# Moving and stretching the second top-16 choice of each token tile beside the one-hot work of a PEER expert kernel

### Which function is being tuned?

```python
def retrieve(xb):                                  # xb: a block of 128 tokens
    q = jnp.einsum('td,dhq->thq', xb, w_query)     # 8 heads
    q1, q2 = jnp.split(q, 2, axis=-1)
    s1 = jnp.einsum('thq,hkq->thk', q1, sub_keys[:, 0])
    s2 = jnp.einsum('thq,hkq->thk', q2, sub_keys[:, 1])
    v1, i1 = lax.top_k(s1, 16)                     # first choice, of 128 keys, twice
    v2, i2 = lax.top_k(s2, 16)
    cand = v1[..., :, None] + v2[..., None, :]     # 256 sums per head
    best, pos = lax.top_k(cand, 16)                # second choice
    eid = jnp.take_along_axis(i1*128 + i2, pos)    # expert numbers
    g = jax.nn.softmax(best, axis=-1)
    act = gelu(einsum('td,thkd->thk', xb, u_tab[eid]))
    return einsum('thk,thkd->td', g * act, v_tab[eid])
```

### What does the change do?

For groups 1 to 3 (`g > 0`) `AT_TOP` and `AT_HOT` get values of their own; group 0 keeps its values. Tile 0's second choice goes from blocks 38 to 45.2 to blocks 37.5 to 44.4, tile 1's from 48 to 60.1 to 45 to 56.6, tile 2's from 64 to 76.1 to 57 to 77.9, tile 3's from 80 to 92.1 to 79 to 95.5. The one-hot rows of every tile start 3.5 blocks later, at 50.5, 66.5, 82.5 and 98.5. In each of the five stages that treat eight heads one after the other, each head becomes a step of its own (for group 0 too), so that the work of the blocks can stand between the heads. No instruction is added or taken away.

```diff
-AT_TOP = lambda k, x: (38, 48, 64, 80)[k] + (1.3 if k == 0 else 2.2) * x
-AT_HOT = lambda k, b: (47, 63, 79, 95)[k] + b * 0.5
+AT_TOP = lambda g, k, x: (((38, 48, 64, 80)[k] + (1.3 if k == 0 else 2.2) * x) if g == 0 else
+                          (37.5, 45, 57, 79)[k] + (1.25, 2.1, 3.8, 3.0)[k] * x)
+AT_HOT = lambda g, k, b: ((47, 63, 79, 95) if g == 0 else (50.5, 66.5, 82.5, 98.5))[k] + b * 0.5
...
         def pe_hot(g, k):
-            yield AT_HOT(k, 0) - 1.5
+            yield AT_HOT(g, k, 0) - 1.5
             S.wait_ge(pe, "gate", (g, k))
...
         def dve_top(g, k):
-            yield AT_TOP(k, 0)
+            yield AT_TOP(g, k, 0)
...
-            yield AT_TOP(k, 1)
+            yield AT_TOP(g, k, 1)
             for h in range(8):
+                yield AT_TOP(g, k, 1 + h / 16)
                 S.then_inc(dve.max(out=best[:, h, 0:8], in_=cand[:, h, :]), "top", ("a", g, k, h))
-            yield AT_TOP(k, 1.5)
+            yield AT_TOP(g, k, 1.5)
             for h in range(8):
+                yield AT_TOP(g, k, 1.5 + h / 16)
                 S.wait_ge(dve, "top", ("a", g, k, h))
                 S.then_inc(dve.max_index(out=pos[:, h, 0:8], in_max=best[:, h, 0:8], in_values=cand[:, h, :]), "top", ("i", g, k, h))
...
```

More of the change, by code:

```diff
@@ L1390, in pool_route @@
                 for q in range(4):
-                    yield AT_HOT(k, q * 8 + 7) + 3
+                    yield AT_HOT(g, k, q * 8 + 7) + 3
                     w = k * 4 + q
@@ L1463, in pe_hot @@
             for b in range(32):
-                yield AT_HOT(k, b) + 2
+                yield AT_HOT(g, k, b) + 2
                 w = (g * TPG + k) * 32 + b
@@ L1510, in act_top @@
         def act_top(g, k):
-            yield AT_TOP(k, 4)
+            yield AT_TOP(g, k, 4)
             S.wait_ge(act, "gate", ("gsub", g, k))
@@ L1515, in act_hot @@
         def act_hot(g, k):
-            yield AT_HOT(k, 0) - 1
+            yield AT_HOT(g, k, 0) - 1
             S.wait_ge(act, "ijgtp", (g, k))
@@ L1601, in dve_top @@
             S.wait_ge(dve, "top", ("cand", g, k, 1))
-            yield AT_TOP(k, 1)
+            yield AT_TOP(g, k, 1)
             for h in range(8):
+                yield AT_TOP(g, k, 1 + h / 16)
                 S.then_inc(dve.max(out=best[:, h, 0:8], in_=cand[:, h, :]), "top", ("a", g, k, h))
-            yield AT_TOP(k, 1.5)
+            yield AT_TOP(g, k, 1.5)
             for h in range(8):
+                yield AT_TOP(g, k, 1.5 + h / 16)
                 S.wait_ge(dve, "top", ("a", g, k, h))
                 S.then_inc(dve.max_index(out=pos[:, h, 0:8], in_max=best[:, h, 0:8], in_values=cand[:, h, :]), "top", ("i", g, k, h))
-            yield AT_TOP(k, 2)
+            yield AT_TOP(g, k, 2)
             for h in range(8):
+                yield AT_TOP(g, k, 2 + h / 16)
                 S.then_inc(dve.match_replace(out=cand2[:, h, :], in_to_replace=best[:, h, 0:8], in_values=cand[:, h, :],
                                              imm_value=-1e30), "top", ("r", g, k, h))
-            yield AT_TOP(k, 2.5)
+            yield AT_TOP(g, k, 2.5)
             for h in range(8):
+                yield AT_TOP(g, k, 2.5 + h / 16)
                 S.wait_ge(dve, "top", ("r", g, k, h))
                 S.then_inc(dve.max(out=best[:, h, 8:16], in_=cand2[:, h, :]), "top", ("b", g, k, h))
-            yield AT_TOP(k, 3)
+            yield AT_TOP(g, k, 3)
             for h in range(8):
+                yield AT_TOP(g, k, 3 + h / 16)
                 S.wait_ge(dve, "top", ("b", g, k, h))
@@ L1621, in dve_top @@
                            "top", ("j", g, k, h))
-            yield AT_TOP(k, 3.5)
+            yield AT_TOP(g, k, 3.5)
             S.wait_ge(dve, "top", ("j", g, k, 7))
@@ L1645, in dve_top @@
                                          op=ALU.is_equal), "top", ("eq", g, k))
-            yield AT_TOP(k, 4.5)
+            yield AT_TOP(g, k, 4.5)
             S.wait_ge(dve, "top", ("eq", g, k))
@@ L1652, in dve_top @@
                                          op=ALU.mult), "top", ("mul", g, k))
-            yield AT_TOP(k, 5)
+            yield AT_TOP(g, k, 5)
             S.wait_ge(dve, "top", ("mul", g, k))
@@ L1661, in dve_top @@
                                          in1=eq[:, :, 1, :].rearrange("p (h s) x -> p h s x", s=2), op=ALU.add), "top", (1, g, k))
-            yield AT_TOP(k, 5.5)
+            yield AT_TOP(g, k, 5.5)
             S.wait_ge(dve, "gexp", (g, k))
@@ L1672, in dve_hot @@
             for b in range(16):
-                yield AT_HOT(k, 2 * b)
+                yield AT_HOT(g, k, 2 * b)
                 S.wait_ge(dve, "c_iotab")
```

### What did one profiled run look like?

One profiled execution on the slowest core, in us unless ns is written; L12 is line 12 of the kernel. 1 busy time (PEld: TensorE's weight loads), 2 busy tenths in 40 slices (PEclk: granted clock), 3 DMA queues, 4 the chain that ended last, 5 costly groups with the idle time before them and its releaser, 6 DMA issues.

```text
span 3098.0 us, 44175 instructions; the slowest of 8 cores (3065.3 to 3098.0 us)
## 1 busy us (share of the span) xinstructions
PE 2589.8 (84%) x13049; PEld 1210.9 (39%) x13049; DVE 1964.6 (63%) x5576; ACT 934.8 (30%) x1552; POOL 282.2 (9%) x373
## 2 busy tenths in 40 slices
PE   5976743665346799999999999999999999999997
PEld 1322322322224344444444444444444444444443
DVE  1034341699998478997477899837789973533334
ACT  2115523224435112444211244421124442211111
POOL 1122330221310000000000000000000000000000
PEclk8996666786668899999999999999999999999998
DMA  8998987787543977999976566776556777766662
GB/s 246 190 156 123 130 146 151 150 122 119 101 133 134 250 220 186 240 246 267 250 223 195 157 220 205 246 226 214 184 173 206 225 235 220 231 193 197 195 191 91
DMA packets 243287, 587.49 MB, mean 190 GB/s; under 512 B 14640, under 2 KB 148432, under 8 KB 212464
## 3 DMA queue, kind: packets, MB, share of 16 engines
q1 hardware_dynamic: 203488, 415.47, 45.0%
q0 software_dynamic: 39568, 169.20, 26.9%
HBM read 560.30 MB, written 158.37 MB: 232 GB/s over the span
## 4 chain that ended last, share of the span: by engine, by line
PE 56%; DVE 22%; DMA 10%; issue 8%; ACT 2%; POOL 1%; DVEq 1%; SPq 0%; ACTq 0%; POOLq 0%
PE pp_psX L1484 21%; PE pp_psY L1495 21%; DVE sb_hotB L1683 3%; DVE sb_hotB L1686 3%; PE pp_psS L1451 3%; PE pp_psW L490 3%; PE pp_psX L741 2%; DVE sb_acc L1708 2%; PE pp_psW L1473 2%; DMA sb_wr<-w_in 1%; DVE sb_P L1695 1%; PE pp_psY L858 1%; DVE sb_eq L1650 1%; DVE sb_eq L1656 1%; DVE sb_eq L1643 1%
## 5 line engine op out<-in xcount | busy, mean ns | idle before, releaser
L1484 PE MATMUL pp_psX<-sb_h2T,sb_U 128*128 128x512 bf16 x4096 | 976.1, 382 | 24.3 <-DMA sb_U<-u_scr 24.1
L1495 PE MATMUL pp_psY<-sb_V,sb_P 128*128 128x512 bf16 x4096 | 967.0, 379 | 6.9 <-DVE sb_acc L1708 2.9
L1538 ACT ACTIVATE sb_gl<-pp_psX 128x512 bf16<-128x512 f32 x512 | 305.6, 597 | 1201.6 <-PE pp_psX L1484 1195.6
L1484 PEld LDWEIGHTS pp_psX<-sb_h2T,sb_U 128*128 128x128 bf16 x4096 | 394.7, 98 | 470.3 <-issue 38.6
L1495 PEld LDWEIGHTS pp_psY<-sb_V,sb_P 128*128 128x128 bf16 x4096 | 390.9, 98 | 452.6 <-issue 16.1
L1695 DVE TENSOR_TENSOR sb_P<-sb_gl,sb_Wc 128x512 bf16<-128x512 bf16 x512 | 216.6, 423 | 543.7 <-ACT sb_gl L1538 395.7
L1708 DVE TENSOR_TENSOR sb_acc<-pp_psY,sb_acc 128x512 f32<-128x512 f32 x480 | 330.1, 688 | 116.5 <-PE pp_psY L1495 116.3
L1530 ACT ACTIVATE sb_Wst<-pp_psW 128x512 bf16<-128x512 f32 x512 | 299.6, 595 | 312.7 <-PE pp_psW L1473 311.7
L1473 PE MATMUL pp_psW<-sb_hotA,sb_hotB 128*128 128x128 bf16 x2048 | 207.1, 227 | 57.7 <-DVE sb_hotB L1686 46.9
L1473 PEld LDWEIGHTS pp_psW<-sb_hotA,sb_hotB 128*128 128x128 bf16 x2048 | 158.0, 101 | 175.4 <-issue 88.3
L1686 DVE TENSOR_TENSOR sb_hotB<-sb_hotB,sb_ijgT 128x1024 bf16<-128x1024 bf16 x256 | 197.6, 772 | 0.0
(11 more groups left out here) (183 smaller groups left out, 2213.8 us busy)
## 6 DMA issues: line engine op xcount, KB each, us to landing
sb_U<-u_scr SPq DMA_DIRECT2D x240, 512.0 KB, 5.8
sb_V<-v_scr SPq DMA_DIRECT2D x120, 1024.0 KB, 6.1
gate_scr<-sb_Wst POOLq DMA_DIRECT2D x64, 1024.0 KB, 8.9
sb_Wc<-gate_scr SPq DMA_DIRECT2D x64, 1024.0 KB, 12.3
sb_wm<-w_mod SPq DMA_DIRECT2D x12, 2048.0 KB
u_scr<-peer_ut POOLq DMA_DIRECT2D x48, 512.0 KB, 16.0
v_scr<-peer_vt POOLq DMA_DIRECT2D x48, 512.0 KB, 14.1
sb_wk<-wk_scr SPq DMA_DIRECT2D x16, 1024.0 KB, 10.9
```

The lines of the kernel that those rows point to most:

```text
L1484: mm = pe.matmul(psX[n % 2][:], lhsT=U[n // 2 % NU][:, n % 2, kc, :], rhs=h2T[g % 2][:, kc, :], start=(kc == 0), stop=(kc == KC - 1))
L1495: mm = pe.matmul(psY[n % 2], lhsT=P[ch % 2][:, b, k * 128:(k + 1) * 128], rhs=V[(2 * ch + half) % 3][:, b, :], start=(b == 0), stop=(b == ...
L1538: S.then_inc(act.activation(out=gl[n % 3][:], in_=psX[n % 2][:], func=AF.Gelu_apprx_tanh), "gelu", n)
```

### How fast was the old version?

| | us |
|---|---|
| median of 3 runs | 3107.45 (3099.32 to 3115.03) |
| profiled execution, its own time | 3099.08 |
| its span, slowest core (all cores 3065.3 to 3098.0) | 3098.0 |
| TensorE busy | 2589.8 (84%) |
| VectorE busy | 1964.6 (63%) |
| ScalarE busy | 934.8 (30%) |
| GpSimd busy | 282.2 (9%) |

### Did it help?

Faster: a run takes 1.2% less time than it did.

With the change the kernel takes 0.9881 of the time before, 95% interval 0.9834 to 0.9927: of 3107.45 us that is 3070.5 us, 36.9 us less. The profiled execution took 3059.18 us, its span 3058.1 us (cores 3022.1 to 3058.1; before 3065.3 to 3098.0). The mean over the cores fell from 3085.5 to 3040.7 us.

A forecast was written before the change was run, and what follows sets the result against it. The prediction took TensorE to bound the passes, except where VectorE holds it up. It summed 32 us from passes 1 and 2 and 6 us from pass 0 to 38 us, 3107 - 38 = 3069 us, range 3048 to 3099 us.

The forecast's parts named there:

- TensorE is full except where VectorE holds it up: In the passes TensorE was taken as the full engine, losing time only to VectorE, about 63 us over three passes.
- A pass loses 6.3 us around tile 0's gate and 3 times 5.0 us beside the rows; the change levels VectorE's work: Per pass, about 21 us of TensorE time lost around tile 0's gate and beside one-hot rows; the change levels VectorE's work.
- The transposes come about 4.5 blocks behind the gate: In TensorE's list the gate's transposes would stand about 4.5 blocks behind the gate instead of right on it.
- Three quarters of the loss come back in passes 1 and 2, 16 us each: In passes 1 and 2 three quarters of the loss would be won back, 2 x 16 = 32 us.
- Tile 1's last third still collides with tile 0's rows: The last third of tile 1's second choice would still meet tile 0's one-hot rows; no size of its own.
- In pass 0 DMA takes most of it back, 6 us stay: In pass 0, with DMA queues at 0.98, a faster TensorE mostly meets later data, so only 6 us are won.
- Single heads (each head a step of its own) in group 0 are worth nothing: Issuing each head as its own step in group 0 should be worth nothing.
- The late store of the weights could make it slower: Last weights stored 3.5 blocks later could delay U and the next pass's weights, for about 3125 us; chance of slower 0.05.

### Why was the prediction right on the time, and where its terms were off?

The prediction was 3069 us, 38 us less, and 3070.5 us were measured. The main cause of the gain is the distance between the gate and the transposes that wait for it. Before, TensorE's list had the transposes 0.35 block (tile 0) or 1.4 blocks (tiles 1 to 3) behind the end of the second choice; VectorE was behind its plan, TensorE stopped at the transposes, and VectorE then ran out of work. The routing part of a pass (from block 38's `sb_P` product to block 127's, in pass 1) took 365.0 us before and 344.7 us with the whole change. With the one-hot rows alone moved 3.5 blocks later it took 349.9 us, so 15.1 of the 20.3 us; with the rows alone moved 1.5 blocks, which leaves the next tile's choice beside them nearly as long as before (11.6 blocks instead of 12.1), 351.2 us; with the choices moved 3.5 blocks along with the rows, so that the distance was the old one, 364.2 us. The kernel with the rows alone 3.5 blocks later took 0.9877 of the time before, the one with the old distance 1.0000. The intervals of the ratios of the rows alone and of the whole change (0.9877 and 0.9881) are too wide to be told apart; the four passes together took 1991.3 us with the rows alone, 1976.9 us with the whole change and 2027.5 us before.

- *TensorE is full except where VectorE holds it up.* Right in the main. Of TensorE's 47.7 us of waits in passes 1 and 2 before, on the slowest core, 39.8 were for VectorE and 7.9 for a load (`sb_wk`). These passes went from 534 to 511 and 515 us, and the pass without routing stayed at 437.6.
- *A pass loses 6.3 us around tile 0's gate and 3 times 5.0 us beside the rows; the change levels VectorE's work.* The 6.3 us were read rightly as the transposes' wait: blocks 38 to 50 went from 51.5 to 44.7 us. The 3 times 5.0 were put down to VectorE being overfull, and this was half wrong. In blocks 66 to 82 VectorE was busy for 64.36 of 69.12 us, so it was idle for 4.8 us, as TensorE was; with the rows moved alone the stretch took 66.2 us with the same 64.36 us of VectorE's work. Of the 7.0 us won there, 2.9 came with the later rows and 4.1 with the stretching of the choices after that. The busy time of 33.90 us in one 34 us window and 29.31 in the next, which the prediction quotes, held this already: a full half and a half with idle time are no steady overload. Over blocks 38 to 127 the stretching of tiles 2 and 3 was worth 6.2 us, and moving tiles 0 and 1 ahead cost 1.0.
- *The transposes come about 4.5 blocks behind the gate.* That holds for tile 0 (4.6 blocks); it is 8.45 for tile 1, 3.1 for tile 2 and 1.5 for tile 3, hardly more than before. Tile 3's transposes had no wait all the same, and blocks 82 to 98 went from 68.4 to 64.4 us: there the choice is stretched, and VectorE was in time at nearly the old distance. Stretched choices at the old distance for all tiles were not run, so what levelling alone would win is open.
- *Three quarters of the loss come back in passes 1 and 2, 16 us each.* Too small: 22.7 and 18.6 us (20.3 of it in blocks 38 to 127 of pass 1), nearly the whole 21 us that a pass was said to lose. *Tile 1's last third still collides with tile 0's rows*: right, blocks 50 to 66 still take 66.5 us where blocks 66 to 82 take 62.1.
- *In pass 0 DMA takes most of it back, 6 us stay.* The size was near, 9.2 us, but the reason is not shown. Blocks 38 to 98 became 17.7 us shorter (259.0 to 241.3, means of the cores) and blocks 98 to 127 7.4 us longer (113.7 to 121.1), and TensorE's waits for U over the three passes rose from 24.1 to 36.2 us. A TensorE that is faster ahead can't be the whole of it: with the rows only 1.5 blocks later blocks 38 to 98 were 15 us shorter, blocks 98 to 127 took 113.4 us, no longer than before, and pass 0 took 507.3 us, 15.3 less. In all six kernels with the rows 3.5 blocks later these last blocks took 116.9 to 121.9 us, 116.9 even where the blocks ahead were only 1.6 us shorter. This points to the later rows; by what way they delay U stays open. The 9.2 us are also no steady figure: with the heads issued together at the same places pass 0 took 525.3 us, 2.7 more than before.
- *Single heads (each head a step of its own) in group 0 are worth nothing.* Not shown either way. The passes start at 1025.0 us in the mean of the cores against 1019.2 before, and at 1021.0 us with the heads together, but the cores of one run differ by 29 to 44 us there, and with the new places for group 1 alone, which keeps the single heads, cores 0 to 3 started at 1021.4 us against 1020.9 before. In blocks 38 to 127 of pass 1 single heads cost 1.4 us at the new places and 2.4 at the old ones, a cost that the prediction did not have.
- The total came out right by luck in part. In the profiled executions the passes won 50.6 us in the mean of the cores, not 38, while 5.8 us were lost ahead of them, and the slowest core, which is what counts, won less than the mean (39.9 against 44.8 us of span). And the measured gain of 36.9 us has an interval of 22.7 to 51.6 us, so the closeness of 1.5 us says little.
- *The late store of the weights could make it slower.* In passes 1 and 2 it showed nothing: blocks 98 to 127 take 107.0 us against 106.9. In pass 0 it is not ruled out as a part of the 7.4 us above.

### What carries over to other kernels?

An engine with an in-order list pays for a wait not by what waits but by all that stands behind it. Before levelling the load of a producer, look whether its consumer is put right behind it in the other engine's list. Moving the consumer by about the longest wait seen adds no instruction: the longest was 6.7 us here, and moving the rows by 1.5 blocks, some 6 us, brought 13.8 of the 20.3 us that the whole change won in the routing part of a pass. Over all four passes that small move won 45.3 of 50.6 us (one profile of each kernel), as the end of pass 0 did not grow longer with it. Where two engines feed each other, compare the busier one's busy time with the length of the stretch. Idle time in it (4.8 of 69.12 us here) says that stops in turn are a part of the loss; once most of it is gone (1.8 of 66.16 us), load is what is left, and levelling pays (62.14 us).

### What was not expected of the hardware?

Whole stretches of a pass repeat to 0.1 us on eight cores and across three kernels (blocks 98 to 127 in pass 1: 108.5 us with the rows alone later, with tiles 0 and 1 moved, and with choices and rows both later). A stop of 6.34 us costs more than itself: the eight matmuls behind it took 3.31 instead of 1.89 us. And while a single execution is that regular inside the passes, its cores reach the first pass at times that lie 35 us apart (1002 to 1037 us in the kernel before), about as much as the whole gain.
